# A hybrid encoder layer on eight cores: token tiles turned as 32-bit pairs, keys stored by feature, and waits and loads moved

**Trace summary.** The page is one execution under the profiler, slowest core; times in us unless marked ns, Lnnn a source line. Parts: engine busy times, 40 slices in busy tenths (PEclk is TensorE's granted clock), DMA queues, the critical chain, the costliest instruction groups (busy, mean ns, idle before and its releaser), DMA issues.

```text
span 4266.7 us, 71899 instructions; the slowest of 8 cores (4260.0 to 4266.7 us)
## 1 busy us (share of the span) xinstructions
PE 3993.8 (94%) x23928; PEld 2006.2 (47%) x23928; DVE 1886.9 (44%) x3404; ACT 1626.1 (38%) x3087; POOL 388.0 (9%) x610
## 2 busy tenths in 40 slices
PE   5899899997999999999999999999999999999887
PEld 2444444443444444444444444454444444445445
DVE  2443443443354444445345454444444454444443
ACT  3344233441243434334244434334343433434221
POOL 1101101001010100101010100101010010101000
PEclk9899999998999999999999999999999999999999
DMA  8698867664453535435353534535364554635646
GB/s 175 123 171 193 190 163 211 166 206 167 146 189 128 190 136 165 169 136 185 134 198 134 188 137 137 186 129 193 141 192 137 157 165 136 185 134 182 163 132 235
DMA packets 122293, 704.64 MB, mean 165 GB/s; under 512 B 13416, under 2 KB 18536, under 8 KB 61928
## 3 DMA queue, kind: packets, MB, share of 16 engines
q1 hardware_dynamic: 108528, 625.33, 43.9%
q0 software_dynamic: 13296, 67.38, 9.9%
q10 hardware_dynamic: 120, 7.34, 0.4%
HBM read 691.31 MB, written 83.39 MB: 182 GB/s over the span
## 4 chain that ended last, share of the span: by engine, by line
PE 86%; DVE 4%; DMA 3%; issue 3%; ACT 3%; POOL 0%; another core or an unknown queue 0%; SPq 0%; DVEq 0%; ACTq 0%; POOLq 0%
PE psd L373 54%; PE psd L380 23%; PE psT L419 3%; PE psS L399 3%; PE psO L439 2%; DMA wring<-wsc 1%; PE psd L388 1%; DMA wsc<-wring 1%; ACT pr L658 1%; DMA xbuf<-xp 1%; DVE psS L777 1%; ACT junk L620 1%; DVE arena L921 0%; PE psT L462 0%; DVE on L843 0%
## 5 line engine op out<-in xcount | busy, mean ns | idle before, releaser
L373 PE MATMUL psd<-xT,wring 128*128 128x512 bf16 (+1 forms) x10880 | 2428.2, 375 | 32.7 <-DVE va L902 23.7
L373 PEld LDWEIGHTS psd<-xT,wring 128*128 128x128 bf16 x10880 | 1019.8, 98 | 1097.6 <-issue 66.4
L380 PE MATMUL psd<-wring,arena 128*128 128x512 bf16 x2904 | 670.3, 379 | 11.1 <-DVE arena L921 11.1
L658 ACT ACTIVATE pr<-psS,nmx 128x640 bf16<-128x640 f32 (+5 forms) x512 | 376.0, 734 | 558.8 <-DVE nmx L777 373.8
L917 DVE SCALAR_TENSOR_TENSOR sa<-sa,psd 128x512 f32<-128x512 f32 (+1 forms) x374 | 251.3, 672 | 644.3 <-ACT sa L725 643.3
L666 ACT ACTIVATE pT<-psT 128x640 bf16<-128x640 bf16 (+4 forms) x512 | 325.4, 636 | 523.1 <-PE psT L419 481.4
L777 DVE CUSTOM_DVE_ANT_1 psS<-psS,bias 128x640 f32<-128x640 f32 x336 | 278.3, 828 | 437.3 <-PE psS L399 437.0
L725 ACT ACTIVATE sa<-psd 128x512 f32<-128x512 f32 (+1 forms) x374 | 217.8, 582 | 548.0 <-PE psd L373 432.7
L380 PE MATMUL psd<-wring,xT 128*128 128x512 bf16 x1728 | 392.3, 385 | 33.9 <-DMA wring<-wsc 32.7
L380 PEld LDWEIGHTS psd<-wring,arena 128*128 128x128 bf16 x2904 | 267.8, 98 | 291.0 <-issue 13.6
L1009 POOL TENSOR_SCALAR vae<-var 128x1 f32<-128x1 f32 x198 | 60.5, 305 | 2955.5 <-ACT junk L620 2954.6
(11 more groups left out here) (89 smaller groups left out, 2670.0 us busy)
## 6 DMA issues: line engine op xcount, KB each, us to landing
wring<-wsc SPq DMA_DIRECT2D x390, 1024.0 KB, 6.0
wring<-wsc SPq DMA_DIRECT2D x91, 768.0 KB, 4.8
wring<-wt POOLq DMA_DIRECT2D x52, 1024.0 KB, 11.8
xbuf<-xp SPq DMA_DIRECT2D x64, 512.0 KB, 9.2
yp<-xbuf SPq DMA_DIRECT2D x64, 512.0 KB, 8.3
xst<-xp SPq DMA_DIRECT2D x60, 512.0 KB, 9.3
wsc<-wring SPq DMA_DIRECT2D x26, 1024.0 KB, 10.2
wring<-wt POOLq DMA_DIRECT2D x11, 768.0 KB, 9.5
```

Of the source, the lines that this page charges most:

```text
L373: ins = e.matmul(psf[b].ap(0, [[1, g.n]]), lhsT=wu(k0 + kc, c0, 128), rhs=rhs.ap(kc * 512, [[1, g.n]]), start=(kc == 0), stop=(kc == nk - 1))
L380: ins = e.matmul(psf[b].ap(0, [[1, 512]]), lhsT=lhs.ap((k0 + kc) * 512 + sub * 128, [[1, 128]]), rhs=wu(kc, 0, 512), start=(first and kc = ...
L658: e.activation(out=pr[k % 2].ap(c0, [[1, w]]), in_=slot(g.t, k).ap(c0, [[1, w]]), func=AF.Exp, scale=-1.0, bias=nmx.ap(k % 2, [[1, 1]]), a ...
```

**Starting point.**

| | before |
|---|---|
| median time of the runs | 4276.93 us |
| the profiled execution's own time | 4268.26 us |
| its span (slowest core) | 4266.7 us |
| spans of the 8 cores | 4260.0 to 4266.7 us |
| granted TensorE clock, mean of a core | 0.983 to 0.986 |
| PE busy | 3993.8 us, 94% of the span, 23,928 matmuls |
| VectorE busy | 1886.9 us, 44% |
| ScalarE busy | 1626.1 us, 38% |
| GpSimd busy | 388.0 us, 9% |
| chain that ended last | PE 86%, DVE 4%, DMA 3%, issue 3%, ACT 3% |
| HBM | 691.31 MB read, 83.39 MB written |

**Computes.**

```python
def mixer(xn, conv_prefix, attn_fn, w_in, w_conv, w_conv_out, w_attn_out, w_out):
    proj = xn @ w_in                                  # 1024 -> 5120
    cb, cc, ch, q, k, v, ga, gb = jnp.split(proj, splits, axis=-1)
    cv, conv_state = causal_conv(cc * ch, conv_prefix, w_conv)
    ya = (cb * cv) @ w_conv_out
    o, new_k, new_v = attn_fn(heads(q), heads(k), heads(v))   # own chunk of 64 and 8 before, bias, softmax
    yb = o.reshape(B, L, ATT_DIM) @ w_attn_out
    merged = jax.nn.sigmoid(ga) * ya + jax.nn.sigmoid(gb) * yb
    return merged @ w_out, conv_state, new_k, new_v

def trunk(x, ...):
    m, cs, nk, nv = mixer(rmsnorm(x, g_mix[l]), ...)
    x = x + m
    x = x + swiglu(rmsnorm(x, g_ffn[l]), w_ff1[l], w_ff3[l], w_ff2[l])   # 1024 -> 2816 -> 1024
    return rmsnorm(x, g_final), conv states, the newest 512 rows of k and v
```

**Modification.**

- Both norms' tokens: `xn` is viewed as 512 float32 words, each a pair of neighbouring bf16 features. Four 32-bit transposes with a float32 identity take the place of eight bf16 ones. VectorE reads the two halves of a pair with a step of two, and the rows of `w_in`, `w1`, `w3` and the gains are laid out on the host so that chunk 2j holds the even features of 256 and chunk 2j + 1 the odd ones.
- Keys are stored from the by-feature bank, as [512 features, tokens] (`kp`, `kn`), and turned on the host; the by-token projection for the store is gone.
- The two score buffers of a stream's first tile are the halves of `psS`, so `psd` has four banks throughout; every first tile (ti = 0), not tile 0 alone, has two score buffers.
- The O step comes at p + 7 where it came at p + 5.
- The waits for copies of q, k and v stand at their first readers; the one for `hid` ahead of the w2 matmuls is cut into three by chunk group.
- The two copies of old cache rows to the outputs, both at t = 3, are eight, at t = 4 to 11.
- At the start, weight unit 0 waits for the first 128 rows of x and units 1 to 4 for the third 128 rows; bias and the staged x wait for units 1 and 2. Units are copied to the scratch two units ahead of their use.

```diff
-                at[p + 5].append(("O", k // 8))
+                at[min(last, p + 7)].append(("O", k // 8))
...
+        identf = sbt("identf", [128, 128], F32)
+        xnp = [TT(h.bitcast(F32), [128, 512]) for h in xn_h]
...
-        psS = [pst("psS", 1024)[0], psf[2]]
+        psS = pst("psS", 1024)[0]
...
         def slot(t, k):
-            return psS[k % 2 if t == 0 else 0]
+            return TT(psS.h, [128, 1024], 512 * (k % 2) - (512 - 128 * (k // 8)) if two_slots(t) else 0)
...
             def turn_tokens(norm, t, sub):
                 b = turn((s_xT[norm], 4 * t + sub + 1), "xt", norm, t, sub)
                 e.wait_ge(s_xn[norm], 4 * t + sub + 1)
-                for kc in range(8):
-                    ins = e.transpose(out=psb[b].ap(kc * 128, [[1, 128]]), in_=xn[sub].ap(kc * 128, [[1, 128]]),
-                                      identity=ident.ap(0, [[1, 128]]))
+                for kc in range(4):
+                    ins = e.transpose(out=psf[b].ap(kc * 128, [[1, 128]]), in_=xnp[sub].ap(kc * 128, [[1, 128]]),
+                                      identity=identf.ap(0, [[1, 128]]))
...
-                    if nx.storing:
-                        for sub in range(nx.subs):
-                            b = turn((s_st, n_st[t + 1, "k", sub]), "kst", t + 1, sub)
-                            close(tokens(wu, sub, xT0, 0, 8, b), "kst", t + 1, sub)
...
                 if nx:
                     free(t, "v")
-                    e.wait_ge(s_q, 8 * (t + 1) + 8)
-                    e.wait_ge(s_kT, 4 * (t + 1) + 4)
-                    e.wait_ge(s_va, 4 * (t + 1) + nx.subs)
...
+                        if hf == 0 and sub == 0:
+                            e.wait_ge(s_hh, 22 * t + k0 + nk)
                         if kg == 0:
-                            if hf == 0 and sub == 0:
-                                e.wait_ge(s_hh, 22 * t + 22)
...
-                if t < 0:
-                    held[2] = held[3] = (s_ex, 32)
-                    c["banks"] = 4
...
             def to_features(norm, t, sub):
                 e.wait_ge(s_pe, PEN["xt", norm, t, sub])
-                e.tensor_tensor(out=(xT0, xT1)[norm].ap(sub * 128, [[512, 8], [1, 128]]),
-                                in0=psb[BANK["xt", norm, t, sub]].ap(0, [[128, 8], [1, 128]]),
-                                in1=cst.ap(8 * norm, [[1, 8], [0, 128]]), op=ALU.mult).then_inc(s_xT[norm])
+                e.tensor_tensor(out=(xT0, xT1)[norm].ap(sub * 128, [[1024, 4], [512, 2], [1, 128]]),
+                                in0=psb[BANK["xt", norm, t, sub]].ap(0, [[256, 4], [1, 2], [2, 128]]),
+                                in1=cst.ap(8 * norm, [[2, 4], [1, 2], [0, 128]]), op=ALU.mult).then_inc(s_xT[norm])
...
         def gpsimd_program(e):
-            for n in range(NS):
-                cast_load(e, n)
...
-            for sub in range(4):
+            e.wait_ge(d_x[0], 16)
+            cast_load(e, 0)
+            root(0, 0, 0)
+            e.wait_ge(d_x[2], 16)
+            for n in range(1, NS):
+                cast_load(e, n)
+            for sub in range(1, 4):
                 root(0, 0, sub)
...
-                if USE[n] == cast_uses(kind) - 1:
-                    store_unit(n)
+                for early in (range(3) if n == 0 else (n + 2,)):
+                    if early < len(UNITS) and USE[early] == cast_uses(UNITS[early][1]) - 1:
+                        store_unit(early)
```

More of the change, by code:

```diff
@@ L186, in build_program @@
     convo = dout("convo", [128, 64])
-    kp = dout("kp", [PB, KVR, AD])
+    kp = dout("kp", [PB, 4, 128, KVR])
     vp = dout("vp", [PB, KVR, AD])
-    ks = dout("ks", [SB, KVR, AD])
+    ks = dout("ks", [SB, KVR - SL, AD])
+    kn = dout("kn", [4, 128, SB * SL])
     vs = dout("vs", [SB, KVR, AD])
@@ L201, in build_program @@
         xst = [sbt(f"xst{i}", [128, 1024], F32) for i in range(2)]
-        xn = [sbt(f"xn{i}", [128, 1024], BF16) for i in range(4)]
+        xn_h = [es.enter_context(nc.sbuf_tensor(f"xn{i}", [128, 1024], BF16)) for i in range(4)]
+        xn = [TT(h, [128, 1024]) for h in xn_h]
+        xnp = [TT(h.bitcast(F32), [128, 512]) for h in xn_h]
         junk = sbt("junk", [128, 1024], BF16)
@@ L316, in build_program @@
                 for which in ("k", "v"):
-                    for sub in range(g.subs):
-                        n_st[g.t, which, sub] = k = k + 1
+                    for i in range(4 if which == "k" else g.subs):
+                        n_st[g.t, which, i] = k = k + 1
         w_here, casts, loads = {}, [0] * NS, [0] * NS
@@ L328, in build_program, with two_slots @@
         for (t, which, sub), k in n_st.items():
-            per_buf[(k - 1) % 4] += 1 if t < SAMPLE else 2
+            per_buf[(k - 1) % 4] += 2 if t == SAMPLE and which == "v" else 1
             st_dma[k] = per_buf[(k - 1) % 4]
+        def two_slots(t):
+            return geos[t].prompt and geos[t].ti == 0
         def slot(t, k):
-            return psS[k % 2 if t == 0 else 0]
+            return TT(psS.h, [128, 1024], 512 * (k % 2) - (512 - 128 * (k // 8)) if two_slots(t) else 0)
         def tensor_program(e):
-            c = {"pe": 0, "bank": 0, "banks": 2}
+            c = {"pe": 0, "bank": 0}
             held = {}
@@ L353, in turn @@
                 b = c["bank"]
-                c["bank"] = (b + 1) % c["banks"]
+                c["bank"] = (b + 1) % 4
                 open_bank(b, emptied)
@@ L393, in scores @@
                 ps = slot(g.t, k)
-                open_bank(("S", k % 2 if g.t == 0 else 0), (s_ex, UB[g.t] + k + 1))
+                done = UB[g.t] + k - (1 if two_slots(g.t) and k >= 1 else 0)
+                if done > 0:
+                    e.wait_ge(s_ex, done)
                 if g.prompt:
@@ L397, in scores @@
                     hc = h // 2
+                    if s == 0 and h % 2 == 0:
+                        e.wait_ge(s_q, 8 * g.t + 2 * hc + 2)
+                        e.wait_ge(s_kT, 4 * g.t + hc + 1)
                     for (col, w, ring) in score_pieces(g, s):
@@ L403, in scores @@
                     q = qz.ap(p * 1024 + s * 128, [[1, 128]])
+                    if s == 0:
+                        e.wait_ge(s_q, 8 * g.t + 2 * p + 2)
+                        e.wait_ge(s_kT, 4 * g.t + p + 1)
                     e.matmul(ps.ap(0, [[1, 512]]), lhsT=q, rhs=kT.ap(p * 1024 + (s % 2) * 512, [[1, 512]]),
@@ L433, in values @@
                         open_bank("O", (s_on, 4 * g.t + s + 1))
+                        e.wait_ge(s_va, 4 * g.t + s + 1)
                     e.wait_ge(s_pt, UB[g.t] + k + 1)
@@ L445, in values @@
                         open_bank("O", (s_oT, 4 * g.t + 2 * s + 2))
+                        e.wait_ge(s_va, 4 * g.t + s // 2 + 1)
                     e.wait_ge(s_pt, UB[g.t] + k + 1)
@@ L522, in tensor_program @@
                     for m in range(4):
-                        features(wu, 0, m * 128, nx, xT0, 8, (s_kT, 4 * (t + 1) + m + 1), "k", t + 1, m)
-                    if nx.storing:
-                        for sub in range(nx.subs):
-                            b = turn((s_st, n_st[t + 1, "k", sub]), "kst", t + 1, sub)
-                            close(tokens(wu, sub, xT0, 0, 8, b), "kst", t + 1, sub)
+                        emptied = (s_st, n_st[t + 1, "k", m]) if nx.storing else (s_kT, 4 * (t + 1) + m + 1)
+                        features(wu, 0, m * 128, nx, xT0, 8, emptied, "k", t + 1, m)
                     free(t, "k")
@@ L635, in bank, with store_copy @@
                 return psf[BANK[name]]
-            def store_copy(t, which, sub, src):
-                k = n_st[t, which, sub]
+            def store_copy(t, which, i, w, src):
+                k = n_st[t, which, i]
                 if k > 4:
                     e.wait_ge(d_st[(k - 1) % 4], 16 * st_dma[k - 4])
-                e.activation(out=st[(k - 1) % 4].ap(0, [[1, 512]]), in_=src.ap(0, [[1, 512]]),
+                e.activation(out=st[(k - 1) % 4].ap(0, [[1, w]]), in_=src.ap(0, [[1, w]]),
                              func=AF.Copy).then_inc(s_st)
@@ L690, in scalar_program @@
                 nx = geos[t + 1] if t + 1 < NT else None
[L691 to L695, removed]
+                if 4 <= t < 12:
+                    i = (t - 4) // 2
+                    dst, src, rows = (ks, ck, KVR - SL) if t % 2 == 0 else (vs, cv, KVR)
+                    e.dma_start(out=bass.AP(dst, i * rows * AD, [[AD, KVR - SL], [1, AD]]),
+                                in_=bass.AP(src, (i * KVR + SL) * AD, [[AD, KVR - SL], [1, AD]])).then_inc(d_roll, 16)
                 if nx:
@@ L707, in scalar_program @@
                     if nx.storing:
-                        for sub in range(nx.subs):
-                            store_copy(t + 1, "k", sub, bank("kst", t + 1, sub))
+                        for m in range(4):
+                            src = bank("k", t + 1, m)
+                            e.wait_ge(s_kT, 4 * (t + 1) + m + 1)
+                            store_copy(t + 1, "k", m, nx.n, src)
```

(49 more changed lines are left out.)

**Forecast.** TensorE was taken to bound the kernel (busy 94% of the span, 86% of the chain of waits). The sum was 4277 - 33 - 19 - 90 (waits) + 25 = 4160 us; forecast 4155 us, range 4090 to 4215 us.

**Effect.** Change in run time: -2.8%.

| | before | after |
|---|---|---|
| median of all runs | 4278.11 us | 4207.28 us |
| ratio, 95% interval | | 0.9722 (0.9686 to 0.9759) |
| the profiled execution's own time | 4268.26 us | 4170.12 us |
| its span (slowest core) | 4266.7 us | 4168.6 us |
| spans of the 8 cores | 4260.0 to 4266.7 us | 4121.9 to 4168.6 us |

The ratio compares undisturbed runs alone and the medians do not, so the ratio decides: 0.9722 x 4276.93 is about 4158 us, 2.8% faster. Predicted were 4155 us and faster by over 2%.

What follows compares the result with a forecast made beforehand.

Steps and rivals of the forecast that it cites:

- The key projection, 33 us: On TensorE, the second key projection for storing disappears: 144 matmuls at 0.227 us each, so 33 us less.
- The transposes, 19 us less: On TensorE, token transposes fall from 1,056 to 528; at 0.12 us for each 32-bit one, 19 us less.
- The other side: A 32-bit transpose takes 0.62 us with four exposed weight-load parts, 327 us where 82 were; the time is about 4,390 us.
- The outputs' transposes two segments later, 35 of 43.6 us: Of TensorE's 43.6 us wait behind the normalised outputs, 35 us go because their transposes come two segments later.
- Copies to the scratch earlier, 20 of the 32.7 us wait on weight loads: Weight copies to the scratch are issued two units earlier, taking away 20 of 32.7 us of waits.
- The start, where x lands ahead of most weight loads, 15 of 47.7 us: At the start, the first rows of x land ahead of four of five weight loads: 15 of 47.7 us less.
- The barrier on the values' copy moved to where they are read, 20 us: The barrier on the values' copy moves to where the values are read, saving 20 of 23.7 us of waits.
- the 25 us held back: 25 us added back, since waits may return at the next one and ScalarE's softmax may set the first tile's pace.

**Why the prediction came out right, and where its steps missed.**

The main cause of the gain is the order of transfers in the first four of 17 steps. With the two 3.67 MB cache copies split and moved, alone, the kernel before went from 4264 us to 4223 us on its median core (ratio 0.9884; 34 us less over all executions); with weight units copied to the scratch two units earlier, alone, to 4241 us (ratio 0.9941); with these two and the order of the start put back, the kernel after went from 4131 to 4200 us, so it lost 70 of its 133 us (medians over the cores whose clock was not lowered). The second cause is work taken away: computing the by-token key projection again costs 32 us. The 31 us that are left of the 133 hold the later place of the outputs' transposes, which costs 8 us by itself, and barriers and banks that no run tested.

- *The key projection, 33 us.* Right: with the 144 matmuls back the kernel took 4163 us where it took 4131, so TensorE is the limit in those steps, and nothing hides them.
- *The transposes, 19 us less.* Mis-sized: there was no gain. A 32-bit transpose cost 0.157 us, twice a 16-bit one (0.078), not the 0.12 that was taken; its weight load took 148 ns against 101. With the 16-bit form back the cores took 4126 to 4134 us, median 4129 against 4131. The other side, four exposed weight loads and 0.62 us for each transpose, did not happen either, and its time was mis-added: with the other terms of the sum it gives some 4424 us, not 4390. The Trainium skill, "TensorE: Matmul & The Clock Gate", section "Weight-path perf modes", has the fast weight load only for types other than FP32; the trace agrees in direction, 148 against 101 ns.
- *The outputs' transposes two segments later, 35 of 43.6 us.* This step failed. Another wait ends just behind that one: with the division out of the way TensorE waited 45.0 us for ScalarE's copy out of the same bank. With the transposes back at their old place, in the kernel after, the waits swapped again, the score matmuls waited 6.1 us for ScalarE where they waited 20.8, and the kernel took 4121 us where it took 4129 (medians over all executions, of the cores whose clock was not lowered): the move cost 8 us.
- *Copies to the scratch earlier, 20 of the 32.7 us wait on weight loads.* The wait went (to 2.7 us), but for another reason, and this is the step that was wrong in kind. With the early copies alone it grew to 39.0 us in all; with the cache copies split and moved alone it fell to 2.3 us. The two copies, 7.3 MB on a queue of their own, stretched weight loads from 6 to 42 us. The prediction put nothing down for them. What the early copies do give, 19 to 23 us, goes through GpSimd: its merges of gates, which TensorE needs, stood 21 us behind a slot that was still being copied out.
- *The start, where x lands ahead of most weight loads, 15 of 47.7 us.* A little small: TensorE's first work comes at 14.7 us, not 33.8, and the first final norm 18 us sooner than with the old order put back (351.2 against 368.9 us).
- *The clock.* Not in the sum at all. The mean granted clock of a core was 0.983 to 0.986 before and 0.989 to 0.991 after, on the cores where it was not lowered; in 200 us of step 3 it was 0.92 with the waits and 1.00 without. 30 us of waiting cost that step 34 to 37.
- *The barrier on the values' copy moved to where they are read, 20 us.* In the trace its wait of 23.7 us is gone, and so is one of 11.1 us ahead of the w2 matmuls; neither was tried alone. Steps 4 to 14 are 37 to 43 us shorter, by the core compared, of which some 22 are the key projection of three tiles; the other 15 to 21, and a few at the start and the end, are what is left for these barriers and the four banks. That these are the cause is argued from the waits, not shown.

So two terms that were not there, 54 us together, were made up by others that were too small: the order of transfers behind the start gave 52 us (the 70 less 18 of the start) where 20 were put down, the start 3 more, the rest 31 where 20 were put down for the values' barrier, and the 25 us held back were not needed. The sum took 117 us off, the cores whose clock was not lowered lost 133, and the 4158 us of the slowest core are nearer to the forecast because a stretch of lowered clock added 27 us to some cores (below). The forecast itself, 4155 us, stands 5 us under its own sum of 4160 with no term for it. The time was met by luck, by a sum whose parts were not.

**What to carry to other kernels.**

A wait is worth its time only if nothing else ends just behind it: before crediting a later place for an operation, look at the next releaser of the same bank, and at what the operation will stand in front of. Bulk copies that nobody waits for can be cut into small pieces and spread over several steps, which took 34 us off here; find them by the landing time of the loads beside them (42 against 6 us), not by their own queue's share, which was 0.4%. And an engine that both issues transfers and computes passes each slot's wait on to its computation, as GpSimd did here with 21 us, of which TensorE lost 11.

**What the runs showed of the hardware.**

After a long wait TensorE's clock was halved for a while. In the kernel before, core 2, within the wait of 20.6 us that ended at 1005.9 us, just behind it, and 4 us later:

```profile
990.00:1000.00 10.00, 0.00 (x0) 0.00 (x0) 0.00 (x0) 0.00 (x0) 0.00 (x0) 0.50 0.25 107
1006.00:1008.00 2.00, 2.00 (x6) 0.65 (x5) 0.00 (x0) 0.00 (x0) 0.00 (x0) 0.50 0.17 74
1010.00:1020.00 10.00, 10.00 (x48) 4.58 (x47) 3.85 (x6) 4.68 (x8) 1.62 (x5) 1.00 0.26 111
```

A granted clock of 0.50 is the lower of the two levels, 1.2 GHz, and 1.00 is 2.4 GHz.

Another kind of lowered clock made most of the spread among the cores after. In the windows from 1100 to 1280 us of the kernel after, core 1, then core 4:

```profile
1100.00:1280.00 180.00, 179.20 (x858) 82.68 (x856) 78.67 (x131) 63.80 (x114) 16.81 (x24) 0.83 0.47 152
```

```profile
1100.00:1280.00 180.00, 178.90 (x1032) 88.56 (x1031) 88.58 (x151) 72.47 (x131) 16.07 (x22) 1.00 0.49 166
```

Both are busy throughout, and core 1 does 858 matmuls at a granted clock of 0.83 where core 4 does 1032: the engine was not idle and the level is not 0.50, so this is not the half clock after a wait. It costs such a core some 27 us (its step 4 takes 270 us, not 243), most of what sets cores 0 and 1 (4165 and 4169 us) apart from cores 2 to 5 (4122 to 4134). Cores 6 and 7 (4157 and 4153 us) have such a stretch from about 3020 to 3190 us. The Trainium skill, "TensorE: Matmul & The Clock Gate", section "Seeing it yourself", tells of a peak-current limiter that takes a whole die to 13/16 of the clock and holds it there while dense matmuls run on its cores. In this execution the level fits (0.81 from 1120 to 1260 us; 0.83 with the edges of the window), but neither the duration nor the reach: with all eight cores busy the mean clocks were 0.981 to 0.991, and of that die only cores 0 and 1 fell. What started the stretch no run shows.
